# A weight-streaming encoder layer: other row sizes for its loads, and a shifted order in the mixer

## The diff under test

The y products of a group go one tile later (the last group's stay), the first half's norm and transposes two and one tile later, the split for a group's third tile goes behind the convolution of its first, and 12 light chunks go into a group where 11 did. The first 178 chunks are loaded one at a time (rows of 8 KB) into the ring of ten. From tile 25 of W_PA on, up to four chunks make a load (rows of up to 32 KB, 4 MB) in a ring of twelve, which also covers the place of the split weights; the last 15 chunks are loaded two at a time again, and only they keep the limit on loads in flight.

```diff
-LOAD = 2 * CHUNK
+LOAD, EARLY_LOAD = 2 * CHUNK, CHUNK
+LATE_RING, LATE_LOAD = 12 * CHUNK, 4 * CHUNK
+LATE_TILE = 9
 LANDINGS = 12
+TAIL = 15
 IN_FLIGHT = 2 * LOAD
...
-LIGHTS_PER_GROUP = 11
+LIGHTS_PER_GROUP = 12
...
-        extra[g + 1, 1].append(("y", (g,), 0))
-    extra[4, 1].append(("y_norm", (0,), 0))
-    extra[4, 4].append(("y_turn", (0,), 1))
+        extra[g + 1, 2 if g < SSD_GROUPS - 1 else 1].append(("y", (g,), 0))
+    extra[4, 3].append(("y_norm", (0,), 0))
+    extra[4, 5].append(("y_turn", (0,), 1))
...
-            if following and following[0] < SSD_GROUPS:
+            if f and following and following[0] < SSD_GROUPS:
                 add("tall_split", *following)
             add("convolve", g, f)
             for kind, details, turns in extra[g, f]:
                 add(kind, *details, turns=turns)
+            if f == 0:
+                add("tall_split", *following)
...
+    late, = (c for kind, c, t, details in chunk_steps if (kind,) + details == ("wide", W_PA, KT + LATE_TILE))
...
-        ring, most = RING, LOAD
+        ring, most = (LATE_RING, LATE_LOAD) if chunk >= late and chunk < total - TAIL else (LATE_RING, LOAD) if chunk >= late else (RING, EARLY_LOAD)
+        if chunk == late:
+            at = 0
+            held.append((RING, LATE_RING, 1 + max(c for kind, c, t, details in chunk_steps if kind == "tall")))
...
+        if chunk < late < end:
+            end = late
...
+        late_place = list(place)
         ring = sbuf("ring", RING)
...
+        late_ring = sbuf("late_ring", LATE_RING, at=late_place)
...
-                if first >= limited:
+                if first >= len(places) - TAIL:
                     wait_landed(sp_eng, max(m for m in range(n - 1) if sum(loads[i][3] for i in range(m, n + 1)) > IN_FLIGHT))
```

More of the change, by code:

```diff
@@ L245, in load_plan @@
             places.append((n, at + sum(cols[first:c]), cols[c]))
-    return loads, places
+    return loads, places, places[late][0]
 def hybrid_trunk(nc, a, out):
@@ L253, in hybrid_trunk @@
     chunk_of = {(kind,) + details: c for kind, c, t, details in chunk_steps}
-    loads, places = load_plan(chunk_steps)
+    loads, places, late_load = load_plan(chunk_steps)
     with ExitStack() as ctx:
@@ L275, in hybrid_trunk @@
         assert weights_place[0] <= place[0]
+        late_ring = sbuf("late_ring", LATE_RING, at=late_place)
+        assert late_place[0] <= place[0]
         mixer_only = list(place)
@@ L395, in weights_of @@
             n, at, width = places[c]
-            return ring[:, at:at + width]
+            return (ring if n < late_load else late_ring)[:, at:at + width]
         def wait_wide(eng, w):
@@ L440, in _ @@
             sp_eng.dma_start(pack[:], a["pack"]).then_inc(consts_landed, 16)
-            limited = chunk_of["wide", W_GU, 0]
             params = places[chunk_of["wide", W_PA, 0]][0]
             for n, (first, end, at, width, free, begin) in enumerate(loads):
+                here = ring if n < late_load else late_ring
                 if free:
                     sp_eng.wait_ge(chunk_used, free)
-                if first >= limited:
+                if first >= len(places) - TAIL:
                     wait_landed(sp_eng, max(m for m in range(n - 1) if sum(loads[i][3] for i in range(m, n + 1)) > IN_FLIGHT))
                 src = a["weights"][begin:begin + P * width].rearrange("(p c) -> p c", p=P)
-                sp_eng.dma_start(ring[:, at:at + width], src).then_inc(load_landed[n % LANDINGS], 16)
+                sp_eng.dma_start(here[:, at:at + width], src).then_inc(load_landed[n % LANDINGS], 16)
                 if n == 0:
```

## The computation

```python
# x: (1, 256, 2048) float32, DEPTH = 1
def token_mixer(x, ...):
    z, xbc, dt, q, k, v, ga, gb = split(x @ w_in)         # 2048 -> 17472 columns
    xs, bm, cm = split(silu(causal_depthwise_conv(xbc)))  # 4096 + 1024 + 1024 channels
    y = ssd_chunked(xs, softplus(dt + dt_bias), -exp(a_log), bm, cm) + d_skip * xs
    y = group_rms_norm(y * silu(z)) * ssd_norm_w          # 8 groups of 512 channels
    y_att = sliding_window_sink_attention(q, k, v, sinks)
    return (sigmoid(ga) * (y @ w_pa) + sigmoid(gb) * (y_att @ w_pb)) @ w_o

x = layer_norm(alpha * x + token_mixer(x, ...))
gate, up = split(x @ w_gu)                                # 2048 -> 2 x 5632
x = layer_norm(alpha * x + (silu(gate) * up) @ w_down)
```

## Baseline

| | |
|---|---|
| median of 3 runs | 1067.71 us (1062.13 to 1068.65) |
| profiled execution: its own time, its span | 1069.74 us, 1068.0 us |
| spans of the 8 cores | 1060.8 to 1068.0 us |
| granted TensorE clock of the cores, mean | 0.79 to 0.81 |
| TensorE / VectorE / ScalarE busy | 743.2 / 281.7 / 205.0 us |
| weights' queue: share of 16 DMA engines | 98.0% |
| HBM read | 351.67 MB, 330 GB/s over the span |

### Its profile

The page is one execution under the profiler, slowest core; times in us unless marked ns, Lnnn a source line. Parts: engine busy times, 40 slices in busy tenths (PEclk is TensorE's granted clock), DMA queues, the critical chain, the costliest instruction groups (busy, mean ns, idle before and its releaser), DMA issues.

```text
span 1068.0 us, 10440 instructions; the slowest of 8 cores (1060.8 to 1068.0 us)
## 1 busy us (share of the span) xinstructions
PE 743.2 (70%) x4453; PEld 378.8 (35%) x4453; DVE 281.7 (26%) x484; ACT 205.0 (19%) x301; POOL 2.3 (0%) x11
## 2 busy tenths in 40 slices
PE   1688699969997999699955665555654554555545
PEld 0345466747775676477510211000100111110001
DVE  1242655556655645374500001000000000000001
ACT  2141443335442534243300100000000000000000
POOL 0000000000000000000000000000000000000000
PEclk9799799989998999799975686656556667566566
DMA  9999999999999999999999999999999999999996
GB/s 274 334 335 339 337 331 334 336 314 322 339 335 339 332 335 339 327 314 336 339 336 334 337 322 330 339 340 336 343 338 332 339 330 332 340 336 344 329 338 242
DMA packets 25549, 352.60 MB, mean 330 GB/s; under 512 B 2840, under 2 KB 3100, under 8 KB 3484
## 3 DMA queue, kind: packets, MB, share of 16 engines
q1 hardware_dynamic: 25504, 351.94, 98.0%
HBM read 351.67 MB, written 0.26 MB: 330 GB/s over the span
## 4 chain that ended last, share of the span: by engine, by line
DMA 64%; PE 25%; DVE 5%; ACT 3%; issue 2%; SPq 0%; DVEq 0%; ACTq 0%
DMA ring_sb<-weights 64%; PE tall_ps L559 9%; PE wide_ps L540 6%; PE tall_ps L561 4%; PE y_ps L668 2%; ACT w_hi_sb L744 2%; DVE conv_sb L917 2%; DVE w_lo_sb L1022 2%; PE turn_ps L596 1%; PE turn_ps L491 1%; PE y_ps L559 1%; DVE conv_sb L910 1%; DVE proj_sb L904 0%; PE wide_ps L526 0%; ACT L782 0%
## 5 line engine op out<-in xcount | busy, mean ns | idle before, releaser
L559 PE MATMUL tall_ps<-x_hl_sb,w_hi_sb 128*128 128x512 f32 x640 | 233.6, 407 | 9.9 <-DVE proj_sb L904 7.3
L540 PE MATMUL wide_ps<-ring_sb,x_t_sb 128*32 128x512 f32 (+1 forms) x768 | 143.0, 886 | 122.5 <-DMA ring_sb<-weights 121.8
L561 PE MATMUL tall_ps<-x_hl_sb,w_lo_sb 128*128 128x256 f32 x640 | 180.6, 282 | 0.0
L1022 DVE TENSOR_TENSOR w_lo_sb<-ring_sb,w_hi_sb 128x1024 fp32r<-128x1024 f32 (+1 forms) x98 | 117.1, 1214 | 211.0 <-ACT w_hi_sb L744 210.7
L559 PEld LDWEIGHTS tall_ps<-x_hl_sb,w_hi_sb 128*128 128x128 f32 x640 | 121.4, 190 | 72.5 <-issue 34.5
L744 ACT ACTIVATE w_hi_sb<-ring_sb 128x1024 fp32r<-128x1024 f32 (+1 forms) x98 | 100.6, 1045 | 151.7 <-DMA ring_sb<-weights 77.5
L561 PEld LDWEIGHTS tall_ps<-x_hl_sb,w_lo_sb 128*128 128x128 f32 x640 | 122.0, 191 | 0.0
L540 PE MATMUL wide_ps<-ring_sb,hidden_t_sb 128*32 128x512 f32 (+1 forms) x360 | 70.8, 927 | 57.1 <-DMA ring_sb<-weights 57.1
L540 PEld LDWEIGHTS wide_ps<-ring_sb,x_t_sb 128*32 128x32 f32 x768 | 26.2, 143 | 235.6 <-DMA ring_sb<-weights 189.1
L540 PE MATMUL wide_ps<-ring_sb,pack_sb 128*32 128x512 f32 x640 | 85.8, 647 | 20.6 <-DMA ring_sb<-weights 20.6
L1096 DVE TENSOR_TENSOR hidden_sb<-gate_h_sb,wide_ps 128x512 f32<-128x512 f32 (+1 forms) x3 | 1.9, 643 | 269.1 <-PE wide_ps L540 269.1
(11 more groups left out here) (166 smaller groups left out, 447.6 us busy)
## 6 DMA issues: line engine op xcount, KB each, us to landing
ring_sb<-weights SPq DMA_DIRECT2D x151, 2048.0 KB, 14.7
ring_sb<-weights SPq DMA_DIRECT2D x15, 1536.0 KB, 9.5
ring_sb<-weights SPq DMA_DIRECT2D x2, 1792.0 KB, 10.9
x_raw_sb<-x_win SPq DMA_DIRECT2D x1, 2048.0 KB, 19.1
ring_sb<-weights SPq DMA_DIRECT2D x2, 1024.0 KB, 10.1
ring_sb<-weights SPq DMA_DIRECT2D x1, 1600.0 KB, 35.1
ring_sb<-weights SPq DMA_DIRECT2D x2, 512.0 KB, 6.7
pack_sb<-pack SPq DMA_DIRECT2D x1, 801.0 KB, 7.1
```

The source lines that it names most:

```text
L540: mm = pe.matmul(wide(w)[OWN * j:OWN * j + OWN, first:first + n], stationary(w, k), weights[:, n * j:n * j + n], start=k == 0 and not resi ...
L559: pe.matmul(bank, hi[:, cols], x.rearrange("p o t -> p (o t)"), start=m == 0 and k == 0, stop=False, skip_group_check=True)
L561: mm = pe.matmul(bank[:, 0:SEQ], lo[:, cols], x[:, 0, :], start=False, stop=m == 1 and k == KT // 2 - 1, skip_group_check=True)
L1022: V.tensor_tensor(w_lo[:, m, 0:n], weights[:, cols], w_hi[:, m, 0:n].bitcast(F32), ALU.subtract).then_inc(lo_done, 1)
```

## Expected

One queue moving 352.6 MB of weights was taken to bound the kernel nearly everywhere. 5.6 us won, 6 us lost and 2.5 us won net 2 us, 1066 us; hoped-for further gains made 1062 us likeliest, range 1044 to 1080.

## Timing with the edit

New time over old: 0.9941, so faster.

| | before | after |
|---|---|---|
| median | 1067.09 us (9 runs) | 1059.96 us (9 runs) |
| ratio to before, 95% interval | | 0.9941 [0.9923, 0.9959] |
| profiled execution: span of the slowest core | 1068.0 us | 1058.6 us |
| TensorE / VectorE / ScalarE busy | 743.2 / 281.7 / 205.0 us | 717.8 / 280.1 / 204.8 us |
| weights' queue: share of 16 DMA engines | 98.0% | 98.4% |

What follows compares the result with a forecast made beforehand.

Steps and rivals of the forecast that it cites:

- 5.6 us of idle queue won in the mixer: Mixer: the ring fills in three 80 us windows (DMA share 0.98, 0.99, 0.96); nearly all 5.6 us expected back.
- 6 us lost to rows of 8 KB: First 178 chunks: rows of 8 KB cost 1.1% of some 553 us, 6 us more.
- 2.5 us won by rows of 32 KB: Later loads: rows of 32 KB give back 0.6% of some 438 us, 2.5 us.
- the hope: Behind the mixer: more bytes in flight, and fewer waits, may give some us more, making 1062 us likeliest.
- bytes moved forward save nothing: Mixer's twelfth light chunk a group: the eight chunks moved forward save nothing by themselves.
- The wait at y: Mixer: TensorE waits 29.4 us for the last transposed x tile before seven y products; costs only what the ring can't cover.
- The other way that the forecast feared: Row price: at 35 ns fixed, 8 KB rows cost 25 us, 32 KB rows return 10; kernel takes 1077 us.

## Review

### Why the prediction was right

The kernel took 1067.1 us before and 1059.96 us after (ratio 0.9941). The forecast was 1062 us, a gain of 0.5%, most likely within 1%. Its sum was 5.6 us of idle queue won in the mixer, 6 us lost to rows of 8 KB and 2.5 us won by rows of 32 KB: 2 us net, or 1066 us. A further 4 us were hope, put on more bytes in flight and fewer waits behind the mixer. Direction and size hold, and the idle queue was rightly seen. That the number came so near 1062 us is in part luck: the hope failed, and what made up for it is no effect of the change that a run shows.

- **Main cause, as far as the runs show it: the weights' queue no longer idles in the mixer.** Its share between 80 and 520 us went from 0.99 to 1.00 (mean of eight cores), worth 4.4 us. Forecast were 5.6 us, from three windows of the slowest core: this step was right. The rate rose by more than the share, from 332.8 to 337.8 GB/s, 6.5 us. The other 2 us are a full queue that moved more bytes (336.2 GB/s per unit of share before, 337.8 after), although its rows had been halved, which by itself cost 0.9% when it was tried later. No part of the change that was run explains them.
- **Of the parts tried alone, the order is the one whose gain is clear of noise.** With the moved y products and split alone the kernel took 0.9970 [0.9952, 0.9987] of the kernel before, some 3.2 us, and six cores held 342 GB/s at a full queue; the two others had a granted clock of 0.84 in the mixer, and their TensorE, busy nearly without a gap, held the queue back to 334. The twelfth light chunk alone gave 0.9991 [0.9971, 1.0012]: bytes moved forward save nothing, as forecast. The new loads alone gave 0.9990 [0.9968, 1.0012].
- **The wait at y costs nothing by itself, as forecast, and it was named by its last link only.** With the twelfth chunk alone four cores waited 31 to 36 us at y, and with the new loads alone all eight waited 22 to 29 us, at a queue share of 1.00. The forecast saw TensorE wait 29.4 us for a copy of ScalarE. The copy stood in ScalarE's order behind the split of a chunk that had not landed (9.99 us of waiting in one group). TensorE, busy some 395 of 440 us there, then had little slack to use up the chunks that had piled up meanwhile, and the ring filled: that link is inferred from the two traces, not shown by a run of its own. Whether the later y or the later split does it wasn't tried apart.
- **Rows of 8 KB: the rate was nearly as forecast, the time half of it.** Forecast were 1.1% of the early stretch, 6 us. Side by side, the change with 16 KB rows for the first 178 chunks moved 342 GB/s in the mixer against 339 with 8 KB rows, 0.9%, and took 1051.4 us against 1054.1 us, 2.7 us less. 0.9% of those 440 us is 3.9 us; where the rest went wasn't traced. The other way that the forecast feared, 35 ns fixed in each row and 25 us lost, is excluded. The loads were halved with the rows, so the price may be that of a load and not of a row; the forecast put it on the row without a test that tells them apart, and no run here does.
- **Rows of 32 KB: they return more than forecast, and the large loads give part back.** Between 660 and 900 us, where the old kernel had rows of 16 and 12 KB, the rate rose from 336.2 to 341.5 GB/s, 3.7 us against 2.5 us forecast. But the hope that more bytes in flight and fewer waits give some us more failed: with 4 MB loads in a ring of three such places the queue ran short between 900 and 950 us (share 0.97, and 0.94 to 0.96 in three later executions with such loads, against 1.00 in the four without), and between 900 and 1020 us 2.2 us were lost. A second dip of the changed kernel, near 610 us, isn't the large loads' alone: with the order and the light chunks, but loads of 2 MB as before, the share from 560 to 660 us was 0.99 as well. With order and light chunks alone the ratio was 0.9966 [0.9943, 0.9988], with the late loads added 0.9960 [0.9939, 0.9981]: a wash by time.

One thing stays open: why the whole change gave less later. In a later session, where the kernel before took 1054.9 us instead of 1067.1 us, its ratio was 0.9992 [0.9978, 1.0006], some 0.9 us. That agrees with the 2 us net of the forecast's sum and not with the 5 us or so of its 1062 us. The traces, one execution of each kernel, show where part of the difference lies: a full queue moved less in the first session, and under the kernel before most of all. Between 680 and 820 us the kernel before moved 338.0 GB/s at a share of 1.00; three later kernels with the same loads there (the new order, the twelfth chunk, or both) moved 341.9 to 342.1, 1.2% more. The changed kernel rose between the sessions by 0.8% in that stretch (340.8 to 343.6) and by 0.4% in the mixer (337.8 to 339.0). So part of the first comparison's 0.6% is probably not the change. Why a full queue moved less then isn't shown, and the kernel before has no trace from the later sessions.

### What to carry to other kernels

Where a stream of loads sets the pace, look for the stretches in which the queue's share drops under 1.00, and there for an engine that waits, in its program order, for data that its next consumer doesn't need: moving that wait behind the needed copy, with the product that used it one tile later, gave 0.3% by itself. A wait costs nothing while the queue stays full. Measure row size and load size apart: here they grew together, the longer rows moved more bytes, the larger loads took away chunks queued ahead, and the two about cancelled. Test parts of a compound change beside each other, and in one session: here the order alone (0.9970) and the change less its 8 KB rows (0.9960) were both clear of noise, and the whole change, run beside the latter, was not (0.9992).

### What the runs showed of the hardware

At a full queue longer rows moved a little more. Rows of 8 and 16 KB moved 339.0 and 342.0 GB/s between 80 and 520 us (mean of 8 cores). Per row on one of 16 engines that is 386.6 and 766.5 ns; an estimate from these is 7 ns that don't shrink with the row. Rows of 32 KB moved 345.1 GB/s between 680 and 820 us, where kernels with rows of 16 KB moved some 342 in the same session; that is some 1519 ns a row, and 14 ns by the same working. The forecast had worked out 9 ns from rows of 12 and 16 KB.

Two things limit this. Loads grew with the rows: 50 loads more brought 7200 packets more (25504 to 32704), 144 a load, which is its 128 rows and 16 packets under 512 bytes, so the fixed time may belong to the load. And rows of 16 KB themselves moved 343.5 to 344.4 GB/s between 950 and 1020 us, so the step from 16 to 32 KB is little more than what lies between two stretches of one kernel.

The Trainium skill, "DMA: Bandwidth & Descriptors", section "Why small descriptors are slow (HBM only)", gives a fixed overhead of about 3 cycles a packet beside one cycle for each 32 bytes. As an estimate from that page, with each row one packet, 8 KB rows would pay 3 in 256, 1.2%, and 16 KB rows 0.6%. The runs show 0.9% between the two where this estimate gives 0.6%: the same order, and half as much again.
